# Seven block products per pair of row tiles for the attention's output projection

**Profile.** How to read it: one execution, slowest core, us unless ns; L and a number is a source line. 1 busy time by engine, 2 the same in 40 slices (tenths; PEclk the granted TensorE clock), 3 DMA queues, 4 the chain that set the end, 5 groups by cost and what they waited for, 6 DMA issues and landing times. The chain is left out here.

```text
span 1767.4 us, 26877 instructions
## 1 busy us (share of the span) xinstructions
PE 1691.9 (96%) x10109; PEld 971.8 (55%) x10109; DVE 1259.7 (71%) x2082; ACT 763.6 (43%) x1812; POOL 521.6 (30%) x631
## 2 busy tenths in 40 slices
PE   8989999999999999998999999999998889999999
PEld 6534434444446566665444544444434867777775
DVE  2499969999996899995755456455545766777772
ACT  2367877874225244432221242322213654545551
POOL 2502200100112111100252777777721512222220
PEclk9999999999999999999999999999999877999999
DMA  7406440110026112203323555556788543434321
GB/s 232 137 1 227 156 146 15 48 43 30 31 81 259 60 60 95 72 1 111 97 81 91 148 170 168 173 149 180 232 301 278 141 153 93 107 100 106 95 67 51
DMA packets 164056, 211.35 MB, mean 120 GB/s; under 512 B 45608, under 2 KB 114752, under 8 KB 163904
## 3 DMA queue, kind: packets, MB, share of 16 engines
q1 hardware_dynamic: 121944, 153.62, 26.7%
q0 software_dynamic: 16896, 50.35, 9.2%
q10 hardware_dynamic: 25088, 5.66, 1.6%
HBM read 165.86 MB, written 43.74 MB: 119 GB/s over the span
## 5 line engine op out<-in xcount | busy, mean ns | idle before, releaser
L1579 POOL DMA_INDIRECT scores<-in_cache_k,rowidx x128 | 129.1, 1008 | 70.8 <-issue 35.8
L2225 POOL DMA_INDIRECT home<-in_cache_v,rowidx x128 | 132.9, 1038 | 39.0 <-issue 38.4
L1189 DVE MAX8 top_v<-scores 128x8 f32<-128x4100 f32 x32 | 141.6, 4426 | 0.4
L1191 DVE FIND_INDEX8 top_i<-top_v,scores 128x8 uint32<-128x4100 f32 x32 | 141.5, 4422 | 0.0
L1193 DVE MATCH_REPLACE8 scores<-top_v,scores 128x4100 f32<-128x4100 f32 x32 | 141.2, 4413 | 0.0
L186 ACT ACTIVATE junk_topk_h<-key_mask,bs_cand 128x640 f32<-128x640 f32 (+1 forms) x104 | 102.0, 983 | 30.9 <-DVE bs_cand L196 25.8
L965 PE MATMUL acc<-w_out_att,xnT 128*128 128x512 f32 x256 | 112.7, 593 | 0.0
L1399 PE MATMUL ring<-w_out_att,ogT_blk 128*128 128x512 f32 x256 | 111.4, 593 | 1.0 <-ACT ogT_blk L1432 0.9
L965 PE MATMUL acc<-w_kvq,xnT 128*128 128x512 f32 x256 | 111.4, 593 | 0.0
L3612 PE MATMUL PY<-home,ogT_dn 128*128 128x512 f32 x224 | 101.7, 595 | 0.0
L2536 DVE SCALAR_TENSOR_TENSOR y_ch<-x_pad,conv_w,y_ch 128x1024 f32<-128x1024 f32 x72 | 92.5, 1284 | 2.6
(11 more groups left out here) (561 smaller groups left out, 3577.6 us busy)
## 6 DMA issues: line engine op xcount, KB each, us to landing
S_s<-in_dn_w_in SPq DMA_DIRECT2D x24, 512.0 KB, 5.0
qkv_d<-y_ch SPq DMA_DIRECT2D x24, 512.0 KB, 3.4
qkv_t<-qkv_d SPq DMA_DIRECT2D x8, 1536.0 KB, 8.0
home<-in_dn_w_in SPq DMA_DIRECT2D x3, 2048.0 KB, 13.6
x<-in_x_all SPq DMA_DIRECT2D x8, 512.0 KB
w_kvq<-in_att_w_in SPq DMA_DIRECT2D x2, 2048.0 KB, 13.2
qT_d<-qTb SPq DMA_DIRECT2D x8, 512.0 KB, 2.7
gate_d<-sgate SPq DMA_DIRECT2D x8, 512.0 KB, 3.1
```

Of the source, the lines that this page charges most:

```text
L1189: link(dve.max(v, scores[:]))
L1191: dve.max_index(top_i[:, 8 * r:8 * r + 8], v, scores[:])
L1579: pool.indirect_dma_start(rows[:, j % KR, c, :], None, ck, bass.IndirectOffsetOnAxis(ap=idx[:, c, query(j):query(j) + 1], axis=0)).then_in ...
L2225: pool.indirect_dma_start(vg[:, j % VR, c, :], None, cv, bass.IndirectOffsetOnAxis(ap=rowidx[:, c, query(j):query(j) + 1], axis=0)).then_i ...
```

**Old kernel.**

| what | value |
|---|---|
| time, median of 3 runs | 1763.84 us (1762.58 to 1767.06) |
| profiled execution: its own time, its span | 1769.16 us, 1767.4 us |
| busy in the span: TensorE, VectorE, ScalarE, GpSimd | 96%, 71%, 43%, 30% |
| window 545 to 605 us: TensorE, VectorE busy | 58.25, 41.88 us |
| window 605 to 681 us: TensorE, VectorE busy | 74.91, 71.58 us |
| window 681 to 760 us: TensorE, VectorE busy | 78.18, 74.25 us |
| window 834 to 880 us (next stage): TensorE, VectorE busy | 44.62, 35.12 us |
| one selection pass on VectorE (mean of 32 `max`) | 4.426 us |

**Task.**

```python
o = einsum('btgrk,btkgd->btgrd', softmax(logits), v)     # per block of 128 rows, 8 heads of 128
y1 = x + (o * silu(gate)) @ w_out                        # (1024, 1024) @ (1024, 1024), float32
_, idx = top_k(score, 256)                               # sampled rows: 256 of 8200 keys each
```

**Change tried.** Two neighbouring tiles are projected together. Their turned outputs `a11, a12, a21, a22` (tile by half of the 1024 inner columns) and the quarters `b11 .. b22` of `wo` are combined into seven products of four matmuls each instead of eight. The sums of the weights (`T1, T2, T4`, and `b12` in place) are made once by GpSimd, the first of them ahead of the gating of the first tile; the sums of the turned outputs by GpSimd (by VectorE for the last pair). VectorE adds the products up in six steps per pair, with GpSimd adding the shared part. The blocks of products stand at head 6 of tiles 2, 4 and 6 and behind the last head, the first turning at step 17 (tile 2). Of the selection passes 33 stand between the heads, 3 behind the last head, and 5 in the next stage, where the row numbers come later and 4 instead of 8 keys are gathered early.

```diff
-NX_P, NX_B = 55, 93
+NX_P, NX_L, NX_B = 55, 88, 91
-    OG_AT, Y_AT, RES_AT = 3, 4, 5
+    OG_AT, Y_AT = 3, 6
+    ORDER = ("11", "S2", "S1", "12", "S3", "S4", "22")
+    LAST_ORDER = ("11", "12", "S2", "S1", "S3", "S4", "22")
...
+            def sums(p):
+                pool.wait_ge(tp_evac, turned(("og", 2 * p + 1)))
+                if p >= 1:
+                    pool.wait_ge(prod, 7 * p)
+                link(pool.tensor_tensor(S1, a21, a22, ALU.add))
+                pool.tensor_tensor(S2, S1, a11, ALU.subtract)
+                pool.tensor_tensor(a21, a11, a21, ALU.subtract).then_inc(s_ok, 1)
...
-            for k in range(LAST_HALF):
+            pool.wait_ge(once, 32)
+            link(pool.tensor_tensor(T1, b12, b11, ALU.subtract))
+            gated(0)
+            gated(1)
+            pool.tensor_tensor(T2, b22, T1, ALU.subtract).then_inc(t_ok, 1)
+            gated(2)
+            gated(3)
+            sums(0)
+            pool.tensor_tensor(b12, b22, b12, ALU.subtract).then_inc(t_ok, 1)
+            pool.wait_ge(t_ok, 2)
+            pool.tensor_tensor(T4, T2, b21, ALU.subtract).then_inc(t_ok, 1)
+            for k in range(4, LAST_HALF):
                 gated(k)
+                if k % 4 == 0:
+                    rows_out(k // 4 - 1)
+                if k % 4 == 3:
+                    sums(k // 4)
...
-                for a in range(0, DM, 512):
-                    for h in range(H):
-                        ins = pe.matmul(dst[:, a:a + 512], ogT[:, h, :], wo[:, h, a:a + 512], start=(h == 0), stop=(h == H - 1))
-                ins.then_inc(ring_done, 1)
+                for k in range(4):
+                    ins = pe.matmul(dst, left[:, k, :], right[:, k, :], start=(first and k == 0), stop=(end and k == 3), skip_group_check=True)
+                ins.then_inc(prod, 1)
...
-                if i >= 1 and h == OG_AT:
+                if hc == 2 * H + 1:
+                    turn_out(0)
+                if i >= 2 and h == OG_AT:
                     turn_out(i - 1)
-                if i >= 1 and h == Y_AT:
-                    out_proj(i - 1)
+                if i in (2, 4, 6) and h == Y_AT:
+                    for name in ORDER:
+                        product(i // 2 - 1, name)
...
+                    between(dve, first, a)
+                    part1(p)
+                    between(dve, a, b)
+                    out22(p)
+                    out11(p)
+                    between(dve, b, c)
+                    part2(p)
+                    out12(p)
+                    out21(p)
...
-KR, EARLY_KEYS = 8, 8
+KR, EARLY_KEYS = 8, 4
...
-            sp.dma_start(d["y1_d"][NB * P:(NB + 1) * P, :], env["last_rows"]).then_inc(y_out[(NB - 1) % 2], 16)
+            for n in (NB - 2, NB - 1):
+                sp.dma_start(d["y1_d"][rows(n), :], env["last_rows"][:, n % 2, :]).then_inc(y_out[n % 2], 16)
...
+            rounds(0, 2)
             norm(2)
             inputs()
             norm(3)
-            merged()
+            rounds(2, 3)
```

More of the change, by code:

```diff
@@ L1218, in prompt_attend @@
         pT = sb("pT_blk", [P, 2, NB, P])
-        ogT = sb("ogT_blk", [P, H, P])
+        room = keep["xnT"][:].rearrange("p k n -> p (k n)")
+        ogT = [sb("ogT_blk", [P, H, P])[:], room[:, 7680:8704].rearrange("p (h q) -> p h q", h=H)]
+        T1, T2, T4 = (room[:, 2048 * k:2048 * (k + 1)].rearrange("p (h n) -> p h n", h=4) for k in range(3))
+        S1, S2 = (room[:, 6144 + 512 * k:6144 + 512 * (k + 1)].rearrange("p (h q) -> p h q", h=4) for k in range(2))
+        uv = room[:, 7168:7680]
+        half1, half2 = slice(0, 4), slice(4, 8)
+        b11, b12, b21, b22 = (wo[:, hh, 512 * c:512 * (c + 1)] for hh in (half1, half2) for c in range(2))
+        a11, a12, a21, a22 = (ogT[t][:, hh, :] for t in range(2) for hh in (half1, half2))
         ring = ctx.enter_context(nc.psum_tensor("ring", [P, 2, SEQ], F32))
@@ L1235, in prompt_attend @@
         y_ok = sem("y_ok")
+        prod, t_ok, s_ok, s4_ok, s_last, s4_last, p1_ok, u1_ok, u2_ok, c11_ok, c12_ok, c22_ok, px12, pxu2 = (
+            sem("yp_" + t) for t in ("prod", "t_ok", "s_ok", "s4_ok", "s_last", "s4_last", "p1_ok", "u1_ok", "u2_ok", "c11_ok", "c12_ok", "c22_ok", "px12", "pxu2"))
         exp_ok = sem("p_ok")
@@ L1253, in prompt_attend @@
                 uses.append(("l", s + 2))
-            if (h == OG_AT and 1 <= i) or s == NH:
+            if s == 2 * H + 1:
+                turns.append(("og", 0))
+            if (h == OG_AT and 2 <= i) or s == NH:
                 turns.append(("og", i - 1 if s < NH else NB - 1))
-            if (h == Y_AT and 1 <= i) or s == NH:
-                uses.append(("y", i - 1 if s < NH else NB - 1))
+            if (h == Y_AT and i in (2, 4, 6)) or s == NH:
+                uses.append(("y", i // 2 - 1))
             if s < NH:
@@ L1267, in tiles, with made, bank, blocks_before @@
             return hc // H + 1
+        def made(p, name):
+            return 7 * p + (ORDER if p < PAIRS - 1 else LAST_ORDER).index(name) + 1
+        def bank(p, k):
+            return ring[:, at["y", p] % 2, 512 * k:512 * (k + 1)] if k < 2 else ops[:, 0, :]
+        def blocks_before(hc):
+            return sum(H * i + Y_AT <= hc for i in (2, 4, 6))
+        def part(t, c):
+            return x[:, t % 2, 512 * c:512 * (c + 1)]
         def turned(t):
@@ L1298, in _ @@
                     load_gate(i + 2)
[L1299 to L1310, removed]
+                if i % 2 == 1 and i < NB - 1:
+                    sp.wait_ge(y_ok, i // 2 + 1)
+                    for t in (i - 1, i):
+                        sp.dma_start(d["y1_d"][rows(t), :], x[:, t % 2, :]).then_inc(y_out[t % 2], 16)
+                    if i == 1:
+                        sp.wait_ge(heads_out[0], 16 * (4 * (NT // 2 + 1) + 1))
+                    for t in (i - 1, i):
+                        sp.wait_ge(y_out[t % 2], 16 * (t // 2 + 1))
+                        load_x(t + 2)
+                        if t < 2:
+                            sp.dma_start(nxt[:, t, :], d["y1_d"][rows(t), :]).then_inc(x1_in[t], 16)
                 if i == NORM_AT - 2:
@@ L1319, in _, with rows_out @@
             link(pool.memset(mhalf[:], -0.5))
+            def sums(p):
[5 more added lines that the diff above has]
+                pool.tensor_tensor(a21, a11, a21, ALU.subtract).then_inc(s_ok, 1)
+            def rows_out(p):
+                a, b = 2 * p, 2 * p + 1
+                for t in (a, b):
+                    pool.wait_ge(xb_in[t % 2], 16 * (p + 1))
+                pool.wait_ge(u1_ok, p + 1)
+                pool.tensor_tensor(part(a, 1), part(a, 1), uv, ALU.add).then_inc(px12, 1)
+                if p < PAIRS - 1:
+                    pool.wait_ge(s_ok, p + 1)
+                    pool.wait_ge(prod, made(p, "S2"))
+                    pool.tensor_tensor(S2, a12, S2, ALU.subtract).then_inc(s4_ok, 1)
+                pool.wait_ge(u2_ok, p + 1)
+                pool.wait_ge(c22_ok, p + 1)
+                pool.tensor_tensor(part(b, 1), part(b, 1), uv, ALU.add)
+                pool.tensor_tensor(part(b, 0), part(b, 0), uv, ALU.add).then_inc(pxu2, 1)
             def gated(k):
@@ L1380, in weigh @@
                     pe.wait_ge(o_taken, hc - 1)
+                if hc % 2 == 0 and blocks_before(hc):
+                    pe.wait_ge(c12_ok, blocks_before(hc))
                 for k in range(tiles(hc)):
@@ L1390, in turn_out, with product @@
                 turn(("og", i), og[:, i % 2, :], H)
[L1392 to L1396, removed]
-                for a in range(0, DM, 512):
-                    for h in range(H):
-                        ins = pe.matmul(dst[:, a:a + 512], ogT[:, h, :], wo[:, h, a:a + 512], start=(h == 0), stop=(h == H - 1))
-                ins.then_inc(ring_done, 1)
+            def product(p, name):
+                last = p == PAIRS - 1
+                if name == "11":
+                    claim(("y", p))
+                    pe.wait_ge(tp_evac, turned(("og", 2 * p if last else 2 * p + 1)))
+                    dst, left, right, first, end = bank(p, 0), a11, b11, True, False
+                elif name == "S2":
+                    pe.wait_ge(s_last if last else s_ok, 1 if last else p + 1)
+                    pe.wait_ge(t_ok, 1)
+                    dst, left, right, first, end = bank(p, 1), S2, T2, True, True
+                elif name == "S1":
+                    pe.wait_ge(o_taken, NH if last else H * (2 * p + 2) + Y_AT - 1)
+                    dst, left, right, first, end = bank(p, 2), S1, T1, True, False
+                elif name == "12":
+                    pe.wait_ge(p1_ok, p + 1)
+                    dst, left, right, first, end = bank(p, 0), a12, b21, False, True
+                elif name == "S3":
+                    pe.wait_ge(u1_ok, p + 1)
+                    pe.wait_ge(t_ok, 2)
+                    dst, left, right, first, end = bank(p, 1), a21, b12, True, True
+                elif name == "S4":
+                    pe.wait_ge(c22_ok, p + 1)
```

(113 more changed lines are left out.)

41 lines of the change are left out of this document (25 added, 16 removed).

**Predicted.** Between the heads TensorE was taken to set the pace, with VectorE close behind. Terms -15 (saving), +8 (start), +3 (VectorE waits) and +1 (row store) gave -3 us: 1761 us, range 1753 to 1769.

**Outcome.** Change in run time: +0.52%.

The changed kernel takes 1773.15 us (median of 18 runs, 1766.01 to 1784.21) against 1764.98 us of the kernel before in the same rounds: a ratio of 1.0052, 95% interval 1.0035 to 1.0068. It is slower by 8 to 9 us. The profiled executions show 1775.68 us (span 1773.9) against 1769.16 us (span 1767.4), 6.5 us of span.

What follows compares the result with a forecast made beforehand.

Steps and rivals of the forecast that it cites:

- The saving, 15 us: TensorE's projections: four pairs with seven of eight products save 13.9 us, plus about 1 us from a hidden wait.
- The wait at the start, 8 us: Before tile 1 is turned: GpSimd's weight differences and gatings last until about 564.6 us, so TensorE waits 8 us.
- VectorE between the heads, "some 3 us of waits": Between the heads: VectorE's share rises, most between the second and third block, where some 3 us of waits were expected.
- The next stages, "one more row store ahead of its weights costs perhaps 1 us": Next stage: moved passes fall into VectorE's idle time; one more row store ahead of the weights adds perhaps 1 us.
- The way to the slower side: VectorE falls behind at all three blocks and holds up the logits: 12 us instead of 3, 1770 us; slower outcome 0.19.

**Why the prediction was wrong.**

I forecast 1761 us, 3 us under the kernel before and within 0.3% of it, with a range of 1753 to 1769. Measured were 1773.15 us and 0.5% slower. The sum had four terms; two of them were mis-sized.

- **The saving, 15 us: right.** Eight projections took 111.3 us of TensorE (seven of about 13.9, one of 13.97), the four blocks of seven products 96.8: 14.4 us less. The wait of 0.87 us ahead of the last projection went too, 15.3 together.
- **The wait at the start, 8 us: nearly right in size, the cause only a part of it.** I named GpSimd's weight sums ahead of its gating. The wait cost 6.1 us: the first block of products ends 62.23 us after the first logits of the heads, and 56.10 with the three holds that follow taken away. With GpSimd gating first and nothing else changed, nothing was gained (1772.59 us): the queries of tile 2, which came in behind 4 MB of output weights, held TensorE for 6 us at the same time. In the kernel before, a projection block of 13.9 us stood there, and no wait for these queries shows. With this load brought forward too, the second product waited 2.7 us for the sums and then ran at half clock. Only when VectorE, busy 3.4 of 15 us there, made the first two sums did the 6 us come back.
- **VectorE between the heads, "some 3 us of waits": this term failed.** It is 8.7 us. With 12 of its 33 passes taken out of the way the three spans between the blocks of products shrank by 0.9, 2.5 and 5.4 us. For the span that I had named (second to third block) I was about right; the last span, for which I had put nothing, cost most. VectorE was busy 38.4 of 46.2 us in it, so its total work does not explain the wait: a selection pass stands ahead of the last head's mask, TensorE waited 2.6 us for what follows from it, and in this execution about 1.5 us more went to the low clock behind the wait. I had compared totals of work for each stretch and not looked at what stands in front of a mask. With no pass ahead of the last mask, 2.0 us of wait stood at an earlier mask of the same span instead.
- **The next stages, "one more row store ahead of its weights costs perhaps 1 us": this term failed too.** From the last product to the first keys turned the kernel needs 153.8 instead of 147.4 us in the profile, and 150.8 to 151.8 in three variants that left this part alone: 3 to 6 us. Two loads come later: the next weights, behind two row stores instead of one (TensorE waited 2.0 instead of 1.1 us), and the sampled values (2.6 instead of 0.7 us). In the profile of the changed kernel each of the two waits was followed by 1.7 us at the low clock (8.83 instead of 7.13 us for 16 matmuls). With both loads issued first the stretch was 147.6 us again. I had forecast the store as 1 us and no clock behind it.

The main cause of the slower time is that the 15.3 us were used up before the last product ended, 6.1 at the start and 8.7 behind VectorE, and that the next stages then lost up to 6.3 more. The sum of the first three is -0.5, where the last product ends 0.4 us earlier (287.22 us after the first logits, 287.66 before); with the 6.3 it is 5.8, where the keys are turned 5.9 us later. The interventions bear it out: with the moved passes alone, in the heads of the kernel before, the kernel took 1765.91 us (1.001). With the seven products kept, the three holds of the start taken away and the two late loads issued first it took 1763.13 us (0.9995).

The way to the slower side that I gave was close in size: VectorE falling behind the blocks, priced at 12 us and 1770 us. I gave it too little weight. Between the second and third block its mechanism holds: VectorE, busy 74.25 of 79 us in a window of the kernel before, had next to no room left, and in the changed kernel it was busy 60.19 of 61. In the last span it was the place of the passes.

What stays open: the medians differ by 8 to 9 us, the part up to the keys by 5.9 in one profile of each, and the kernel with the start and the loads mended is 8.2 us ahead of the kernel before in its profile up to the keys but only 0.9 us in its medians. The profiled execution of the kernel before lay 4.2 us above its median (1769.16 against 1764.98), and the stretch behind the keys took from 791.2 to 800.7 us in the profiles, so one profile of each kernel does not settle the rest. Why the low clock follows some of these waits and not others stays open too.

**What to carry to other kernels.**

When a block of work is made shorter or moved, list what it used to cover: a load, another engine's preparation, a pass of a side job. Each uncovered wait costs its own length, and the clock behind it can cost as much again (here a wait of 2.7 us was followed by 3.2 us lost at half clock, and one of 2.6 us in two runs by nothing). Where two engines are both over 90% busy, as here between two of the blocks, a cut on one is worth only what the other has left; and an engine busy 83% of a stretch can still hold the other by the order of its work. What the second engine costs in all was seen by making it lighter in one run, and not by adding up busy shares. Holds that end together are found only by removing both: taking away the one that was forecast changed nothing.

**What the runs showed of the hardware.**

The price of a short wait of TensorE was not fixed. The wait of 2.56 us at the last head was followed by eight transposes in 1.94 us in the changed kernel and in 1.07 us in the kernel with start and loads mended. Waits of 1.4 to 1.9 us for the sampled values were followed by the full rate (16 matmuls in 7.13 us) in three runs, and so was one of 2.79 us in a fourth, while one of 2.56 us was followed by 8.83 us in the changed kernel. Waits of 5.2 to 6.1 us for the queries were followed by the lower level (two matmuls in 1.65 us) in all five runs that had them.

Loads that stand ahead delay the one behind them by about their own length: the 512 KB of queries, issued at 538.0 us behind 4 MB of weights, reached TensorE only at 552.5, and at 547.9 with 2 MB of the weights behind them, 4.6 us sooner. Over 533 to 545 us the DMA engines moved 395 GB/s. The Trainium skill ("DMA: Bandwidth & Descriptors", Where 436 GB/s comes from) puts the limit between HBM and SBUF near 358 GB/s for a core and the fabric at 435. The measured rate lies above the first and below the second, so for this kernel on one core the first limit did not hold. At the measured rate 2 MB take an estimated 5.3 us and the 4 MB 10.6.
